# Sum of squares for the norms: eight TensorE matmuls, or a strided VectorE sum and one matmul

## The chip, the cores and the metric

The kernel runs on one core of a Trainium2 chip. The metric is the device time of one launch in microseconds (us). A core has TensorE (PE in the rows, its weight loads PEld), VectorE (DVE), ScalarE (ACT), GpSimd (POOL), the queue that issues transfers (SP), and 16 DMA engines. TensorE runs at one of two clock levels, 2.4 GHz (shown as 1.00) and 1.2 GHz (0.50).

## What is computed

Two layers of a transformer trunk for 1024 prompt tokens and 32 sample tokens, width 1024, all in fp32. Cut to what matters here, a layer is

```
h  = rms_norm(x, g_pre) * (1 + scale) + shift        # NPRE1, then NPRE2 before the MLP
x  = x + gate * rms_norm(mixer(h) @ w_out, g_post)   # NPOST1
x  = x + gate * rms_norm(relu(h @ w_up)**2 @ w_down, g_post)   # NPOST2

def rms_norm(x, g):
    r = rsqrt(mean(x * x, axis=-1) + eps)
    return x * r * g
```

Scale, shift and gate come from a product of silu(c) with w_ada (called the modulation below). So each layer has four norms over the 1024 features of each token.

## The kernel before

Activations are kept with features on the 128 partitions: a tile such as `xr`, `y` or `sq` is [128, 8, 1056], eight feature tiles ("k tiles") for 1056 tokens. The tokens are worked in three column blocks c = 0, 1, 2 of 352 each. The mean over features is thus a sum over partitions and over the eight k tiles. For one norm and one block the steps are:

- ACT squares the block into `sq` (`pre_sq`, line 555, or `post_sq`, line 567).
- PE multiplies each of the eight k tiles of `sq` by `onesd`, the 128 by 128 matrix of 1/D, and adds up in PSUM (`mean`, line 1399). The result is the mean, on every partition.
- ACT takes Ln and Exp of it into `rb` (`norm_rb`, lines 547 and 549).
- DVE multiplies by `rb`. For NPRE that is `pre_rms` into `th` (line 957), then `pre_affine` (line 966); ACT copies the rounded high part to `hh` (`pre_hi`), and DVE leaves the rest in `hl` (`pre_lo`, line 974). For NPOST it is `post_norm`: `y` times `rb` (line 983), then the sum with the residual into `xr` (line 988).

All matrix products are done as three products of high and low parts (lines 1371 to 1373). The order on each engine is written out by hand and kept by semaphores; an engine goes through its program in order. Around the norms it is so:

- NPRE1, at the start of a layer: PE does the eight modulation blocks (`modulate`, line 1405) two at a time and a `mean` after blocks 1, 3 and 5. SP stores `xr` to DRAM, one transfer for each block c (`x_kept`, line 355), behind the transfer of the eighth block of w_ada, which waits until PE has done the fourth modulation block. `pre_rms` of block c waits for that store, as `th` lies where `xr` does:

```
dve.wait_ge(sm("rb_ok"), idx + 1)
dve.wait_ge(sm(f"x_saved{c}"), (l * 2 + pn + 1) * 16)
```

- NPOST1 and NPRE2: the output projection ends with four groups of products for each column block. `mean` of block 0 and 1 stand after a group of the next block, that of block 2 and the three of NPRE2 behind the last group. DVE does `post_norm` three times, then `pre_rms`, `pre_affine` and `pre_lo`, and the MLP's first product waits for `pre_lo` of block 0.
- NPOST2: in the last MLP step 24 down products (q = 0 to 23, eight for each column block) are added into `y` by DVE (line 1349). `mean` of block 0 and 1 stand after q = 13 and q = 21, and `post_norm` of block 0 behind the add of q = 20.

Of the kernel before, what the change touches and what calls it, by code (L numbers as in the profile page):

```python
# [15 lines left out]
ALU = mybir.AluOpType  # L16
ACT = mybir.ActivationFunctionType
AX = mybir.AxisListType
F32 = mybir.dt.float32
# [3 lines left out]
P = 128  # L23
D = 1024
KT = D // P
# [3 lines left out]
CH = TOK // NCH  # L29
# [43 lines left out]
def build(nc, a):  # L73
    ctx = ExitStack()
    with ctx:
        base = 16512

        def at(name, shape, dt, off):
            return nc.alloc_sbuf_tensor_at(name, shape, dt, offset=base + off)
# [16 lines left out]
        mt = o + 2 * FM  # L96
        r_t = [at(f"r_t{i}", [P, CH], F32, mt + i * CH * 4) for i in range(2)]
        u_t = [at(f"u_t{i}", [P, CH], F32, mt + (2 + i) * CH * 4) for i in range(2)]
        rb = [at(f"rb{i}", [P, CH], F32, mt + 5632 + i * CH * 4) for i in range(2)]

        qs = at("qs", [P, 4, TOK], F32, o)
        ks = at("ks", [P, TOK], F32, o + 16896)
# [109 lines left out]
        def sm(name):  # L212
            if name not in S:
                S[name] = sem(name)
            return S[name]
# [715 lines left out]
        def _(dve):  # L931
# [12 lines left out]
            def split_lo(l, n, n0=None):  # L944

                w = w_size(n)
                dve.wait_ge(sm("w_hi"), (l * NW + n + 1) if n0 is None else n0 + 1)
                dve.tensor_tensor(wl[n % 2][:, 0:w], raw[n % 2][:, 0:w], wh[n % 2][:, 0:w].bitcast(F32), ALU.subtract).then_inc(sm("w_lo"), 1)  # L948

            def pre_rms(l, nu, c):  # L950

                pn = 0 if nu == NPRE1 else 1
                cs = slice(c * CH, (c + 1) * CH)
                idx = l * 12 + nu * 3 + c
                dve.wait_ge(sm("rb_ok"), idx + 1)
                dve.wait_ge(sm(f"x_saved{c}"), (l * 2 + pn + 1) * 16)
                dve.tensor_tensor(th[:, :, cs], xr[:, :, cs], rb[(nu * 3 + c) % 2][:, None, :].broadcast_to([P, KT, CH]), ALU.mult).then_inc(sm("nt_ok"), 1)
# [18 lines left out]
            def post_norm(l, nu, c):  # L976

                pn = 0 if nu == NPOST1 else 1
                cs = slice(c * CH, (c + 1) * CH)
                idx = l * 12 + nu * 3 + c  # L980
                x_in = xf if nu == NPOST1 else xr
                dve.wait_ge(sm("rb_ok"), idx + 1)
                dve.tensor_tensor(y[:, :, cs], y[:, :, cs], rb[(nu * 3 + c) % 2][:, None, :].broadcast_to([P, KT, CH]), ALU.mult).then_inc(sm("nt_ok"), 1)
                dve.wait_ge(sm("nt_ok"), idx + 1)
                dve.wait_ge(sm("x_loaded"), l * 32 + 16 * (pn + 1))
                for k in range(KT):
                    for (c0, c1, s_) in stream_pieces(c):
                        ins = dve.scalar_tensor_tensor(out=xr[:, k, c0:c1], in0=y[:, k, c0:c1], scalar=coef[:, 2 * pn + 1, k, s_:s_ + 1],
                                                       in1=x_in[:, k, c0:c1], op0=ALU.mult, op1=ALU.add)
                ins.then_inc(sm("x_ready"), 1)  # L990
# [7 lines left out]
                ins.then_inc(sm("coef_ok"), 1)  # L998

            with dve.Fori(0, DEPTH) as l:  # L1000
                pre_rms(l, NPRE1, 0)
                pre_rms(l, NPRE1, 1)
                pre_rms(l, NPRE1, 2)
                split_lo(l, 0)
# [293 lines left out]

                split_lo(l, W_WO0 + 2)
                split_lo(l, W_WO0 + 3)  # L1300
                post_norm(l, NPOST1, 0)
                post_norm(l, NPOST1, 1)
                post_norm(l, NPOST1, 2)
                pre_rms(l, NPRE2, 0)
                pre_affine(l, NPRE2, 0)
                split_lo(l, W_MLP0)
                pre_lo(l, NPRE2, 0)
                pre_rms(l, NPRE2, 1)
# [9 lines left out]
                def mlp_step(m, last):  # L1318
                    mm = dve.snap(l * MSTEPS + m)
                    n0 = dve.snap(l * NW + W_MLP0 + m * 4)  # L1320

                    def u_square(q):
                        dve.wait_ge(sm("u_relu"), mm * 12 + q + 1)
                        dve.wait_ge(sm("u_ok"), mm * 12 + max(0, q - 1))
                        dve.tensor_tensor(u_t[q % 2][:, :], r_t[q % 2][:, :], r_t[q % 2][:, :], ALU.mult).then_inc(sm("u_sq"), 1)  # L1325

                    def u_lo(q):
                        t, cs = hidden(q)
                        dve.wait_ge(sm("u_hi"), mm * 12 + q + 1)
                        dve.tensor_tensor(ul[:, t, cs], u_t[q % 2][:, :], uh[:, t, cs].bitcast(F32), ALU.subtract).then_inc(sm("u_ok"), 1)  # L1330

                    split_lo(l, W_MLP0 + 1, n0 + 1)
                    for q in range(12):
                        if q == 6:
                            split_lo(l, W_MLP0 + 2, n0 + 2)
                        u_square(q)
                        if q >= 1:
                            u_lo(q - 1)
                    u_lo(11)
                    dve.wait_ge(sm("d_add"), mm * 24)  # L1340
                    for q in range(24):
                        if q == 0:
                            split_lo(l, W_MLP0 + 3, n0 + 3)
                        if q == 14 and not last:
                            split_lo(l, W_MLP0 + 4, n0 + 4)
                        kt, c = (q % 8, q // 8) if last else (q // 3, q % 3)
                        cs = slice(c * CH, (c + 1) * CH)
                        dve.wait_ge(sm("d_mm"), mm * 24 + q + 1)
                        dve.tensor_tensor(y[:, kt, cs], ps[:, DB[last][q], 0:CH], y[:, kt, cs], ALU.add).then_inc(sm("d_add"), 1)  # L1349
                        if last and q == 20:  # L1350
                            post_norm(l, NPOST2, 0)

                with dve.Fori(0, MSTEPS - 1) as m:
                    mlp_step(m, False)
                mlp_step(MSTEPS - 1, True)
                post_norm(l, NPOST2, 1)
                post_norm(l, NPOST2, 2)

# [9 lines left out]
        def _(pe):  # L1368
# [24 lines left out]
            def mean(l, nu, c):  # L1393

                idx, s = l * 12 + nu * 3 + c, (nu * 3 + c) % 2
                pe.wait_ge(sm("sq_ok"), idx + 1)
                pe.wait_ge(sm("ln_ok"), idx - 1 if nu * 3 + c else idx)
                for k in range(KT):
                    ins = pe.matmul(ps[:, 4 + s, 0:CH], onesd[:, :], sq[:, k, c * CH:(c + 1) * CH], start=(k == 0), stop=(k == KT - 1))  # L1399
                ins.then_inc(sm("mean_ok"), 1)  # L1400

            def modulate(out, w):

# [11 lines left out]
            with pe.Fori(0, DEPTH) as l:  # L1415
# [330 lines left out]
                def mlp_step(m, last):  # L1746
                    mm = pe.snap(l * MSTEPS + m)
                    n0 = pe.snap(l * NW + W_MLP0 + m * 4)
                    for q in range(12):
                        b, j, c = up_group(q)  # L1750
                        if q % 6 == 0:
                            pe.wait_ge(sm("w_lo"), n0 + b + 1)
                        if q < 6:
                            pe.wait_ge(sm("h_ok"), l * 6 + 4 + c)
                        pe.wait_ge(sm("u_relu"), mm * 12 + max(0, q - 3))
                        for k in range(KT):
                            ins = step(W_MLP0 + b, ps[:, q % 4, 0:CH], b, j, slice(c * CH, (c + 1) * CH), k, KT, hh, hl)
                        ins.then_inc(sm("u_mm"), 1)
                        if q % 6 == 5:
                            pe.wait_ge(sm("d_add"), mm * 24)  # L1760
                            free_slots(7)
                    for q in range(24):

                        b, j, c = ((q // 4) % 2, q % 4, q // 8) if last else (q // 12, (q // 3) % 4, q % 3)
                        if q % 12 == 0 or last:
                            pe.wait_ge(sm("w_lo"), n0 + b + 3)
                        if q < 3 or last:
                            pe.wait_ge(sm("u_ok"), mm * 12 + 8 + 2 * c)
                        if last:
                            pe.wait_ge(sm("u_relu"), mm * 12 + 12)  # L1770
                        pe.wait_ge(sm("d_add"), mm * 24 + max(0, q - 3))
                        for k in range(HG):
                            ins = step(W_MLP0 + 2 + b, ps[:, DB[last][q], 0:CH], b, j, slice(c * CH, (c + 1) * CH), k, HG, uh, ul)
                        ins.then_inc(sm("d_mm"), 1)
                        if q % 12 == 11 and not last:

                            free_slots(0)
                        if last and q in (13, 21):
                            mean(l, NPOST2, q // 8 - 1)

                with pe.Fori(0, MSTEPS - 1) as m:
# [78 lines left out]
```

## Time and profile before

| | |
|---|---|
| Time of the kernel, median of 3 runs | 3364.75 us (3364.65 to 3367.96) |
| Span of the profiled execution, first to last instruction | 3359.8 us |
| PE busy | 3110.2 us, 93% of the span |
| DVE busy | 1394.0 us, 41% |
| ACT busy | 991.6 us, 30% |
| The 24 means on PE | 132.4 us in 384 records, two for each fp32 matmul |

The profiled execution's own time is its span and the launch around it; the median of the timed runs stands 4.95 us above the span. A share of busy time is a mean over stages with different limits, so the stages around the norms are read one by one. In rows of a timeline the columns are start in us, duration in us, engine, line, operation, tiles (out<-in), and in brackets the idle time before the row and what ended it. "x16" is a count of instructions merged into the row.

### The profile page before, as it was taken

The page shows a single profiled execution, that of the slowest core. Times are in us where ns is not written, and L with a number is a line of the kernel's source. Part 1 is how long each engine was busy: PE and PEld are TensorE (multiplying, and loading weights), DVE is VectorE, ACT ScalarE, POOL GpSimd, SP SyncE. Part 2 cuts the span into 40 slices and gives each one's busy share as a digit, 9 for nine tenths or more (in the row PEclk, how much of TensorE's full clock was granted, in tenths as well). Part 3 has the DMA queues.
Part 4 walks back from the last instruction along what each step waited for, and adds up shares of the span by engine and source line. Part 5 has one row for each costly group of instructions (what it writes and reads, how often), then busy time and mean ns, then how long its engine had stood idle before and what let it go on. Part 6 is the DMA issues. An engine that isn't in the chain of part 4 may idle for free.

```text
span 3359.8 us, 48658 instructions
## 1 busy us (share of the span) xinstructions
PE 3110.2 (93%) x18895; PEld 2793.0 (83%) x18895; DVE 1394.0 (41%) x2502; ACT 991.6 (30%) x1879; POOL 26.2 (1%) x24
## 2 busy tenths in 40 slices
PE   7998988779799999999989989887897999999997
PEld 4998557659699999999859975566596999999997
DVE  3114646741643333333451246477217333333334
ACT  3222445632322212111231234366224111122121
POOL 0000000000000000000000000000000000000000
PEclk8999898879899999999999979788698999999999
DMA  7111220002111111111341113100211111111111
GB/s 251 51 52 55 88 89 2 16 26 102 65 51 49 39 50 42 45 50 38 125 136 51 42 52 126 51 2 15 78 67 60 51 50 37 50 43 45 50 58 71
DMA packets 155830, 203.29 MB, mean 61 GB/s; under 512 B 8352, under 2 KB 131280, under 8 KB 155152
## 3 DMA queue, kind: packets, MB, share of 16 engines
q1 hardware_dynamic: 155680, 201.27, 17.8%
q8 instruction: 96, 1.57, 0.2%
q14 instruction: 54, 0.44, 0.0%
HBM read 170.45 MB, written 31.00 MB: 60 GB/s over the span
## 4 chain that ended last, share of the span: by engine, by line
PE 85%; DVE 7%; issue 4%; ACT 3%; DMA 0%; POOL 0%; DVEq 0%; SPq 0%; ACTq 0%; POOLq 0%
PE ps L1371 22%; PE ps L1373 21%; PE ps L1372 21%; PE ps L1405 5%; PE ps L1399 3%; PE ps L1626 2%; DVE st L1188 1%; PE ps L1603 1%; PE ps L1533 1%; PE ps L1411 1%; PE ps L1542 1%; DVE th L966 1%; DVE ptl L1208 1%; PE ps L1532 1%; PE ps L1590 1%
## 5 line engine op out<-in xcount | busy, mean ns | idle before, releaser
L1371 PE MATMUL ps<-hh,wh 128*128 128x352 f32 x2304 | 755.0, 328 | 44.3 <-DVE hl L974 42.8
L1373 PE MATMUL ps<-hh,wl 128*128 128x352 f32 x2304 | 747.0, 324 | 0.0
L1372 PE MATMUL ps<-hl,wh 128*128 128x352 f32 x2304 | 745.3, 323 | 0.0
L1371 PE MATMUL ps<-uh,wh 128*128 128x352 f32 x1536 | 499.1, 325 | 1.0 <-ACT r_t L902 1.0
L1372 PE MATMUL ps<-ul,wh 128*128 128x352 f32 x1536 | 493.0, 321 | 0.0
L1373 PE MATMUL ps<-uh,wl 128*128 128x352 f32 x1536 | 492.8, 321 | 0.0
L1371 PEld LDWEIGHTS ps<-hh,wh 128*128 128x128 f32 x2304 | 437.7, 190 | 46.8 <-DVE hl L974 34.3
L1372 PEld LDWEIGHTS ps<-hl,wh 128*128 128x128 f32 x2304 | 439.3, 191 | 0.4
L1373 PEld LDWEIGHTS ps<-hh,wl 128*128 128x128 f32 x2304 | 437.7, 190 | 0.0
L1349 DVE TENSOR_TENSOR y<-ps,y 128x352 f32<-128x352 f32 x384 | 198.2, 523 | 435.1 <-PE ps L1373 435.1
L948 DVE TENSOR_TENSOR wl<-raw,wh 128x2048 fp32r<-128x2048 f32 (+1 forms) x90 | 206.2, 2291 | 380.5 <-ACT wh L506 380.5
L506 ACT ACTIVATE wh<-raw 128x2048 fp32r<-128x2048 f32 (+1 forms) x90 | 172.1, 1912 | 582.0 <-PE ps L1721 574.6
L1371 PEld LDWEIGHTS ps<-uh,wh 128*128 128x128 f32 x1536 | 288.6, 188 | 1.7 <-ACT r_t L902 1.2
L1372 PEld LDWEIGHTS ps<-ul,wh 128*128 128x128 f32 x1536 | 288.9, 188 | 0.4
L1373 PEld LDWEIGHTS ps<-uh,wl 128*128 128x128 f32 x1536 | 288.1, 188 | 0.0
L1325 DVE TENSOR_TENSOR u_t<-r_t 128x352 f32<-128x352 f32 x192 | 100.6, 525 | 448.4 <-ACT r_t L902 447.2
L902 ACT ACTIVATE r_t<-ps 128x352 f32<-128x352 f32 x192 | 88.9, 464 | 518.5 <-PE ps L1373 518.5
L1371 PE MATMUL ps<-wh,hh 128*128 128x256 f32 (+1 forms) x720 | 208.3, 289 | 0.0
L1372 PE MATMUL ps<-wl,hh 128*128 128x256 f32 (+1 forms) x720 | 204.0, 283 | 0.0
L1373 PE MATMUL ps<-wh,hl 128*128 128x256 f32 (+1 forms) x720 | 203.1, 282 | 0.0
L1603 PE MATMUL ps<-ident,pbuf 128*128 128x128 f32 x576 | 106.2, 316 | 58.5 <-DVE ptl L1208 58.2
L1399 PE MATMUL ps<-sq,onesd 128*128 128x352 f32 x384 | 132.4, 505 | 19.8 <-ACT sq L567 12.5
(239 smaller groups left out, 4185.6 us busy)
## 6 DMA issues: line engine op xcount, KB each, us to landing
ada_v<-w_ada SPq DMA_DIRECT2D x32, 1024.0 KB, 5.3
raw<-w_up SPq DMA_DIRECT2D x32, 1024.0 KB, 5.2
raw<-w_down SPq DMA_DIRECT2D x32, 1024.0 KB, 4.9
x_kept<-xr SPq DMA_DIRECT2D x12, 1408.0 KB, 7.7
ada_w<-w_ada SPq DMA_DIRECT2D x16, 1024.0 KB, 7.6
raw<-w_in SPq DMA_DIRECT2D x16, 1024.0 KB, 5.0
xf<-x_kept SPq DMA_DIRECT2D x2, 4224.0 KB, 13.6
xr<-x_kept SPq DMA_DIRECT2D x2, 4224.0 KB, 13.6
```

Of the source, the lines that this page charges most:

```text
L506: return act.activation(out, in_, ACT.Copy, **kw)
L902: act.activation(r_t[q % 2][:, :], ps[:, q % 4, 0:CH], ACT.Relu).then_inc(sm("u_relu"), 1)
L948: dve.tensor_tensor(wl[n % 2][:, 0:w], raw[n % 2][:, 0:w], wh[n % 2][:, 0:w].bitcast(F32), ALU.subtract).then_inc(sm("w_lo"), 1)
L1325: dve.tensor_tensor(u_t[q % 2][:, :], r_t[q % 2][:, :], r_t[q % 2][:, :], ALU.mult).then_inc(sm("u_sq"), 1)
L1349: dve.tensor_tensor(y[:, kt, cs], ps[:, DB[last][q], 0:CH], y[:, kt, cs], ALU.add).then_inc(sm("d_add"), 1)
L1371: pe.matmul(out, w_hi, m_hi, start=start and k == 0, stop=False)
L1372: pe.matmul(out, w_hi, m_lo, start=False, stop=False)
L1373: return pe.matmul(out, w_lo, m_hi, start=False, stop=stop and k == nk - 1)
L1399: ins = pe.matmul(ps[:, 4 + s, 0:CH], onesd[:, :], sq[:, k, c * CH:(c + 1) * CH], start=(k == 0), stop=(k == KT - 1))
L1405: ins = pe.matmul(out, sc[:, :, k], w[:, k * 256:(k + 1) * 256], start=(k == 0), stop=(k == KT - 1), skip_group_check=True)
L1603: ins = pe.transpose(ps[:, 4 + g % 2, (kb - k0) * P:(kb - k0 + 1) * P], pbuf[e % 2][:, kb * P:(kb + 1) * P], ident[:, :])
L1626: ins = pe.matmul(out, wv[:, kb, vsl], mv, start=False, stop=(kb == 2 * J + 1 and wv is fvl), skip_group_check=True)
```

## The change

A new function `sum_tiles` on DVE adds the eight k tiles of a block of squares into `ssum` [128, 352], reading `sq` with the k axis innermost. PE's `mean` waits for it and does one matmul. Twelve calls of `sum_tiles` per layer are put into DVE's program, and two means of NPOST2 stand two groups later in PE's.

```
+        ssum = [at(f"ssum{i}", [P, CH], F32, mt + i * CH * 4) for i in range(2)]
...
+            def sum_tiles(l, nu, c):
+
+                idx, s = l * 12 + nu * 3 + c, (nu * 3 + c) % 2
+                dve.wait_ge(sm("sq_ok"), idx + 1)
+                if nu * 3 + c >= 2:
+                    dve.wait_ge(sm("mean_ok"), idx - 1)
+                dve.tensor_reduce(ssum[s][:, :], sq[:, :, c * CH:(c + 1) * CH].rearrange("p k n -> p n k"), AX.X, ALU.add).then_inc(sm("ssum_ok"), 1)
...
+                sum_tiles(l, NPRE1, 0)
+                sum_tiles(l, NPRE1, 1)
                 pre_rms(l, NPRE1, 0)
+                sum_tiles(l, NPRE1, 2)
                 pre_rms(l, NPRE1, 1)
                 pre_rms(l, NPRE1, 2)
...
+                sum_tiles(l, NPOST1, 0)
                 post_norm(l, NPOST1, 0)
+                sum_tiles(l, NPOST1, 1)
                 post_norm(l, NPOST1, 1)
+                sum_tiles(l, NPOST1, 2)
+                sum_tiles(l, NPRE2, 0)
                 post_norm(l, NPOST1, 2)
+                sum_tiles(l, NPRE2, 1)
                 pre_rms(l, NPRE2, 0)
                 pre_affine(l, NPRE2, 0)
+                sum_tiles(l, NPRE2, 2)
                 split_lo(l, W_MLP0)
...
+                        if last and q in (12, 20):
+                            sum_tiles(l, NPOST2, q // 8 - 1)
                         if last and q == 20:
                             post_norm(l, NPOST2, 0)
...
                 mlp_step(MSTEPS - 1, True)
+                sum_tiles(l, NPOST2, 2)
                 post_norm(l, NPOST2, 1)
                 post_norm(l, NPOST2, 2)
...
-                pe.wait_ge(sm("sq_ok"), idx + 1)
+                pe.wait_ge(sm("ssum_ok"), idx + 1)
                 pe.wait_ge(sm("ln_ok"), idx - 1 if nu * 3 + c else idx)
-                for k in range(KT):
-                    ins = pe.matmul(ps[:, 4 + s, 0:CH], onesd[:, :], sq[:, k, c * CH:(c + 1) * CH], start=(k == 0), stop=(k == KT - 1))
-                ins.then_inc(sm("mean_ok"), 1)
+                pe.matmul(ps[:, 4 + s, 0:CH], onesd[:, :], ssum[s][:, :], start=True, stop=True).then_inc(sm("mean_ok"), 1)
...
-                        if last and q in (13, 21):
+                        if last and q in (15, 23):
                             mean(l, NPOST2, q // 8 - 1)
```

DVE's program at the start of a layer (NPRE1), before:

```order
L957 TENSOR_TENSOR th<-xr,rb_62 128x8x352
L955 REGISTER_ALU
L957 TENSOR_TENSOR th<-xr,rb_63 128x8x352
L955 REGISTER_ALU
L957 TENSOR_TENSOR th<-xr,rb_62 128x8x352
```

and with the change, where the lines are 10 higher and `TENSOR_REDUCE` is `sum_tiles`:

```order
L958 TENSOR_REDUCE ssum_64<-sq 128x352
L955 REGISTER_ALU
L958 TENSOR_REDUCE ssum_65<-sq 128x352
L966 ISA
L967 TENSOR_TENSOR th<-xr,rb_62 128x8x352
L955 REGISTER_ALU
L958 TENSOR_REDUCE ssum_64<-sq 128x352
L967 TENSOR_TENSOR th<-xr,rb_63 128x8x352
L967 TENSOR_TENSOR th<-xr,rb_62 128x8x352
```

The third sum stands behind the first `pre_rms`, which waits for a store of `xr`; before, DVE had nothing to do here for PE's means.

DVE's program behind the output projection, with the change, from the second `post_norm` of NPOST1 on (`L993` and `L998`, before `L983` and `L988`):

```order
L993 TENSOR_TENSOR y<-y,rb_62 128x8x352
L998 SCALAR_TENSOR_TENSOR xr<-y,coef,xf 128x352 x8
L955 REGISTER_ALU
L958 TENSOR_REDUCE ssum_65<-sq 128x352
L955 REGISTER_ALU
L958 TENSOR_REDUCE ssum_64<-sq 128x352
L993 TENSOR_TENSOR y<-y,rb_63 128x8x352
```

Two sums now stand between the second and the third `post_norm`, and two more between the third and the first `pre_lo`; before, the `post_norm` calls followed each other and `pre_rms` came next.

DVE's program at the end of the last MLP step (NPOST2), with the change, from the add of q = 23 on:

```order
L1368 TENSOR_TENSOR y<-ps,y 128x352
L955 REGISTER_ALU
L958 TENSOR_REDUCE ssum_65<-sq 128x352
L993 TENSOR_TENSOR y<-y,rb_62 128x8x352
L998 SCALAR_TENSOR_TENSOR xr<-y,coef,xr 128x352 x8
L993 TENSOR_TENSOR y<-y,rb_63 128x8x352
```

The sum of block 2 now stands ahead of the `post_norm` of block 1; before, that `post_norm` followed the add at once.

## Rows read from the trace of the kernel before

**Rows 1.** The page: the chain that ended last, shares of the span by engine.

```profile
PE 85%; DVE 7%; issue 4%; ACT 3%; DMA 0%; POOL 0%; DVEq 0%; SPq 0%; ACTq 0%; POOLq 0%
```

**Rows 2.** The page's groups: instructions, busy us, mean ns, idle before.

```profile
L1399 PE MATMUL ps<-sq,onesd 128*128 128x352 f32 x384 | 132.4, 505 | 19.8 <-ACT sq L567 12.5
```

**Rows 3.** The chain that ended last, 810 to 910 us: start, us, what.

```profile
839.32 4.73 PE ps L1399 x16
...
859.36 4.73 PE ps L1399 x16
...
874.97 12.59 PE ps L1399 x32
```

**Rows 4.** Timeline of layer 0's start: PE, then SP and DVE.

```profile
21.44 10.00 PE L1405 MATMUL ps<-ada_w,sc 128*2 128x256 f32 x32 [2.98 <-DMA ada_w<-w_ada]
...
36.30 7.07 PE L1405 MATMUL ps<-ada_w,sc 128*2 128x256 f32 x32
43.30 5.00 PE L1399 MATMUL ps<-sq,onesd 128*128 128x352 f32 x16
...
60.16 7.07 PE L1405 MATMUL ps<-ada_w,sc 128*2 128x256 f32 x32
...
44.57 6.08 SPq L355 DMA_DIRECT2D x_kept<-xr  x3
...
54.02 3.09 DVE L957 TENSOR_TENSOR th<-xr,rb 128x2816 f32<-128x2816 f32 x1 [47.91 <-DMA x_kept<-xr]
```

**Rows 5.** Windows of 4 us: busy by engine, then granted clock, DMA share, GB/s.

```profile
24.00:28.00 4.00, 4.00 (x12) 1.25 (x11) 0.00 (x0) 0.00 (x0) 0.00 (x0) 0.57 1.09 382
...
36.00:40.00 4.00, 4.00 (x20) 1.48 (x19) 0.00 (x0) 3.49 (x3) 0.00 (x0) 1.00 0.00 0
```

**Rows 6.** Timeline of ACT and DVE behind layer 0's output projection.

```profile
832.17 2.56 ACT L567 ACTIVATE sq<-y 128x2816 f32<-128x2816 f32 x1
...
849.40 3.09 DVE L983 TENSOR_TENSOR y<-y,rb 128x2816 f32<-128x2816 f32 x1 [28.73 <-ACT rb L549]
852.53 4.06 DVE L988 SCALAR_TENSOR_TENSOR xr<-y,coef,xf 128x352 f32<-128x352 f32 x8
869.47 3.09 DVE L983 TENSOR_TENSOR y<-y,rb 128x2816 f32<-128x2816 f32 x1 [12.89 <-ACT rb L549]
...
883.96 3.09 DVE L983 TENSOR_TENSOR y<-y,rb 128x2816 f32<-128x2816 f32 x1 [7.30 <-ACT rb L549]
887.09 5.09 DVE L988 SCALAR_TENSOR_TENSOR xr<-y,coef,xf 128x320 f32<-128x320 f32 x16
...
904.86 3.09 DVE L974 TENSOR_TENSOR hl<-th,hh 128x2816 fp32r<-128x2816 f32 x1 [0.41 <-ACT hh L506]
```

**Rows 7.** Timeline, end of layer 0's MLP to layer 1's modulation: DVE, ACT, PE, SP.

```profile
1658.26 0.52 DVE L1349 TENSOR_TENSOR y<-ps,y 128x352 f32<-128x352 f32 x1 [1.38 <-PE ps L1373]
...
1682.91 5.09 DVE L988 SCALAR_TENSOR_TENSOR xr<-y,coef,xr 128x320 f32<-128x320 f32 x16
1710.13 3.09 DVE L957 TENSOR_TENSOR th<-xr,rb 128x2816 f32<-128x2816 f32 x1 [22.13 <-DMA x_kept<-xr]
...
1683.27 4.99 ACT L555 ACTIVATE sq<-xr 128x2816 f32<-128x2816 f32 x2 [3.52 <-issue]
...
1699.56 5.00 PE L1399 MATMUL ps<-sq,onesd 128*128 128x352 f32 x16
...
1716.42 7.07 PE L1405 MATMUL ps<-ada_w,sc 128*2 128x256 f32 x32
```

**Rows 8.** DVE's groups with shapes apart: busy us, mean ns, idle before.

```profile
L1188 DVE TENSOR_REDUCE st<-ps 128x1 f32<-128x1024 f32 x16 | 19.5, 1220 | 3.0 <-PE ps L1592 2.9
...
L1198 DVE TENSOR_SCALAR pbuf<-pbuf,st 128x1024 f32<-128x1024 f32 x16 | 12.1, 754 | 0.6
...
L1198 DVE TENSOR_SCALAR pbuf<-pbuf,st 128x128 f32<-128x128 f32 x16 | 4.6, 286 | 0.6
L1188 DVE TENSOR_REDUCE st<-ps 128x1 f32<-128x128 f32 x16 | 4.5, 284 | 0.0
```

## The prediction

> **What bounds the kernel now.** I read the chain that ended last first. PE holds 85% of it [rows 1], so time taken from PE mostly counts, unless something else ends a wait in its place. Then the group of the mean's line: 384 records, 132.4 us, idle before it only 19.8 [rows 2]. One mean of eight matmuls takes 4.73 us in the chain where nothing holds PE back [rows 3], so one matmul in place of eight should take 0.6 and save 4.1, 24 times: 99 us if all of it counted. But three kinds of places must be read apart.
>
> At a layer's start PE does modulation pairs and means back to back: a pair 7.07 us, a mean 5.00 [rows 4]. DVE stands idle for 47.91 us there, and what ends its wait is the store of `xr`, at 54.02 [rows 4]. The DMA engines are no bound of this place: they moved nothing from 36 to 40 us [rows 5].
>
> Behind the output projection it turns. DVE waits 12.89 us and then 7.30 us for ACT's `rb`, that is for PE's means; from 883.96 to the end of the first `pre_lo` at 907.95 (904.86 plus 3.09) it works with a gap of 0.41 [rows 6], and the MLP's first product needs that `pre_lo`. So DVE is the path there, and every sum put into that stretch counts in full. At the end of the last MLP step DVE does `post_norm` of three blocks and ends at 1688.00 (1682.91 plus 5.09) [rows 7].
>
> **The price of one strided sum.** Call it d. No row shows DVE reading single elements that lie far apart; here consecutive elements lie 4224 bytes apart (1056 tokens of 4 bytes). The nearest operation is the reduction from PSUM, whose elements are neighbours: 284 ns for 128 elements and 1220 for 1024 [rows 8], so 1.045 ns for each further element, and for 2816 elements 0.284 + 2688 x 1.045 ns = 3.1 us. Below that lies the rate of an operation with one source that reads neighbours from SBUF: 286 and 754 ns [rows 8], 0.52 ns per element, which gives 1.7 us. The upper end, an estimate from the reduction's rows, is two elements' time for each: 0.28 + 2688 x 2.09 ns = 5.9 us. I take 4.5, the middle between 3.1 and 5.9: the two rates of the rows differ by two, so the rate hangs on how the data lie, and this read lacks what both rows have, a neighbour next.
>
> The Trainium skill (Vector Engine (DVE) Microarchitecture Reference, section 5.2, Measured stream behaviour on trn2) states 1.73 ns per column for an operation with one source hopping 4 KiB at every element. By that, as an estimate, d would be about 5.0 us and the sum below +33, some 3398 us; no row of this trace shows such a read, so this stays beside the sum.
>
> **The path, place by place.** Two prices serve throughout. A mean on PE is now 0.6. A pair of modulation blocks that follows a wait costs 10.00 instead of 7.07: the granted clock was 0.57 in 24 to 28 us, behind a wait of 2.98, and 1.00 later [rows 4, 5]. So a mean and a pair after a wait cost 0.6 + 10.0 = 10.6.
>
> *Layer 0's start.* Sums 0 and 1 lie on an idle DVE while PE does the first pair (21.44 to 31.4), so mean 0 and 1 are free to go. The second pair ends at 31.4 + 0.6 + 7.1 = 39.1 instead of 43.3, the store of `xr` follows it from 44.57 to 40.3, and the first `th` from 54.02 to 49.7. The third sum is queued behind this `th` (the order's first listing), so it ends at 49.7 + 3.1 + d = 57.3. PE had reached its third mean at 39.1 + 0.6 + 7.1 = 46.8: a new wait of 10.5 us, on DVE and behind it on DMA. Then 10.6: 67.9, against 67.2 before (60.16 plus 7.07). **+0.7**; what the means gave is given back.
>
> *Behind the output projection, each layer.* Mean 0: squares end at 834.7 [rows 6], the sum at 839.2, PE comes at 839.3 [rows 3]; 4.1 won. `post_norm` 0 starts at 849.40 - 4.1 = 845.3 and lasts 7.2 (849.40 to 856.6), so sum 1 ends at 852.5 + 4.5 = 857.0, while PE comes to mean 1 at 859.36 - 4.1 = 855.3: it waits 1.7, and 4.1 - 1.7 = 2.4 is won, 6.5 in all. `post_norm` 1 starts at 869.47 - 6.5 = 863.0 and ends at 870.2. From here DVE never waits: `rb` for its next steps is ready, since squares, mean and Ln/Exp pass under the other sums. It has the old work, 907.95 - 883.96 = 24.0 with the gap of 0.41 gone (23.6), and four sums: 870.2 + 23.6 + 18.0 = 911.8. Against 907.95: **+3.9**, twice. The third mean's wait of 7.30 and the 6.5 are spent on 18 us of sums. After `pre_lo` 0 the order is as before, so the shift is carried on.
>
> *From layer 0's last MLP step to layer 1's modulation.* The add of q = 20, at 1658.26, comes 4.1 earlier, as only one shortened mean stands ahead of it, and ends at 1654.7. The first sum, behind q = 12, delays adds by 4.5 us, which four PSUM banks ahead of them take up. Then on DVE: sum 1 to 1659.2, `post_norm` 0 (7.2) 1666.4, three adds 1667.9. ACT squares block 2 in 2.56 [rows 6], 1670.4; sum 2 to 1674.9; `post_norm` 1 (7.2) and 2 (8.2) to 1690.3, **+2.3** against 1688.0. In layer 1 this is the end of the kernel's work but for output copies. In layer 0 the next layer's first sum comes after it: DVE's loop jump (ACT shows 3.52 us of issue at 1683.27 [rows 7]; I take 2, between nothing and that) and 4.5 give 1696.8. PE, which had done the first pair early, waits there: a mean and a pair after a wait, 1707.4, where the second pair had ended at 1699.6 before [rows 7]: 7.8 late. The store and the first `th` move with it, 1710.13 to 1717.9, and the third sum, queued behind that `th`, ends at 1717.9 + 3.1 + 4.5 = 1725.5. Another 10.6: 1736.1 against 1723.5 (1716.42 plus 7.07). **+12.6**.
>
> Sum: 0.7 + 3.9 + 12.6 + 3.9 + 2.3 = +23.4 us. It is made on an execution with a span of 3359.8; the median of the timed runs stands 4.95 above, and I put the shift on that: 3364.75 + 23.4 = 3388.2.
>
> By the same steps d = 3.1 gives -0.7 - 3.1 + 7.0 - 3.1 - 0.5 = -0.4; d = 1.7 gives -2.1 - 8.5 + 1.3 - 8.5 - 3.3 = -21; d = 5.9 gives 2.1 + 12.2 + 18.6 + 12.2 + 5.9 = +51. So about 17 us for each us of d.
>
> **The rivals.** A measurement of this kernel can tell about 0.2%, 6.7 us, from no change.
>
> 1. The read runs at the reduction's own rate, d = 3.1: 3364, no change. For it: the reduction is the same operation, with one source [rows 8]; against it: it reads neighbours there.
> 2. Faster: the sum reads from SBUF at the pair rate, d = 1.7, 3344. It decides for faster below d = 2.7, where 17 us per us make 6.7. Against it: the reduction rows take 1220 ns where the pair-rate row takes 754 [rows 8], though from PSUM. The Trainium skill (VectorE: DVE Perf Modes, The perf-mode tier table) also lists this operation at its base rate only, and the row agrees: 1220 ns.
> 3. Every element pays at least double, d = 5.9 or more: 3416 and up. PE's new waits would then show at all four kinds of places. The Trainium skill (SBUF — State Buffer, Specifications) has a penalty where accesses do not stay in one 16-byte line, which is the case here at each element; no run here shows its size.
> 4. All of PE's 99 us counts, as PE has 85% of the chain: 3266. Against it: DVE's idle time before the third `post_norm` is 7.30 where 18 us of sums go in.
>
> **How the numbers follow.** The forecast (d between 3.8 and 5.5, 3376 to 3408) gets 0.5, rival 1 0.2, rival 2 0.06, rival 3 0.21, rival 4 0.03. Faster is rivals 2 and 4, 0.09; same is rival 1, 0.2; slower the forecast and rival 3, 0.71. The range reaches from 3356, in the low part of rival 1, to 3424, past d = 5.9; less than 2 in 10 is left out. The likeliest case's own range is 3376 to 3408.
>
> **What would show it.** The reduction's row: 24 instructions of d each. The first `th` at 49.7 us, and PE's third mean waiting about 10 us for DVE there, at half the granted clock behind it. The first `pre_lo` behind the projection ending 4 us later, with no wait of DVE from the second `post_norm` on. Layer 1's second modulation pair ending late by 8 us. I am wrong above all if d lies elsewhere, or if DVE's order leaves the third sum at a layer's start earlier than I think, which would take some 10 us off each start.

## The result and the profile after

The changed kernel takes 3386.95 us (median of 4 runs, 3384.14 to 3394.18), against 3364.7 us of the kernel before (4 runs on the same chip). The ratio is 1.0074, with a 95% interval of 1.0059 to 1.0088: slower by three quarters of a per cent. The forecast was 3388.

The page of the profile after gives busy time by engine, the shares of the chain that ended last, and the group of the mean's line (instructions, busy us, mean ns, idle before).

```profile
PE 3027.8 (89%) x18559; PEld 2737.8 (81%) x18559; DVE 1505.0 (44%) x2526; ACT 991.7 (29%) x1879; POOL 26.2 (1%) x24
...
PE 79%; DVE 12%; issue 4%; ACT 3%; DMA 1%; POOL 0%; SPq 0%; DVEq 0%; ACTq 0%; POOLq 0%
...
L1420 PE MATMUL ps<-ssum,onesd 128*128 128x352 f32 x48 | 29.5, 708 | 133.1 <-DVE ssum L958 132.7
```

Against [rows 1] and [rows 2], PE's share of the chain went from 85% to 79% and DVE's from 7% to 12%. The mean has 48 records instead of 384 and is busy 29.5 us instead of 132.4. So PE lost 103 us of work, and in its place stands idle time of 133.1 us, nearly all of it for the sum.

The view of the tile `ssum` gives the sum's shortest, median and longest ns, and the stretch in which the 24 lie.

```profile
L958 DVE TENSOR_REDUCE ssum<-sq x24: 4872/5012/5330, 21.2 to 3356.7; 128x352 f32<-128x2816 f32 x24
```

**Layer 0's start**, the timeline of PE and then of DVE (start us, us, engine, line, shapes, idle before and its releaser):

```profile
57.93 1.54 PE L1420 MATMUL ps<-ssum,onesd 128*128 128x352 f32 x2 [10.58 <-DVE ssum L958]
59.40 8.25 PE L1425 MATMUL ps<-ada_w,sc 128*2 128x256 f32 x32
...
49.99 3.09 DVE L967 TENSOR_TENSOR th<-xr,rb 128x2816 f32<-128x2816 f32 x1 [18.92 <-DMA x_kept<-xr]
53.00 4.88 DVE L958 TENSOR_REDUCE ssum<-sq 128x352 f32<-128x2816 f32 x1
```

The answer to [rows 4]: the first `th` comes at 49.99 instead of 54.02, and PE's third mean, which waited for nothing before, waits 10.58 us for the sum queued behind that `th`. The third pair ends at 67.65 instead of 67.23.

**Behind layer 0's output projection**, DVE, with "..." for rows of the old work, which wait for nothing from 877.36 on:

```profile
838.59 5.33 DVE L958 TENSOR_REDUCE ssum<-sq 128x352 f32<-128x2816 f32 x1 [14.09 <-ACT sq L569]
...
857.31 5.15 DVE L958 TENSOR_REDUCE ssum<-sq 128x352 f32<-128x2816 f32 x1
870.26 3.09 DVE L993 TENSOR_TENSOR y<-y,rb 128x2816 f32<-128x2816 f32 x1 [7.80 <-ACT rb L551]
...
877.36 9.82 DVE L958 TENSOR_REDUCE ssum<-sq 128x352 f32<-128x2816 f32 x2
...
895.22 5.01 DVE L958 TENSOR_REDUCE ssum<-sq 128x352 f32<-128x2816 f32 x1
...
903.27 3.08 DVE L976 TENSOR_SCALAR th<-th,coef,mod 128x352 f32<-128x352 f32 x8
906.26 4.98 DVE L958 TENSOR_REDUCE ssum<-sq 128x352 f32<-128x2816 f32 x1
...
913.34 3.10 DVE L984 TENSOR_TENSOR hl<-th,hh 128x2816 fp32r<-128x2816 f32 x1
```

The wait of 7.30 before the third `post_norm` in [rows 6] is gone, and four sums stand in the path. The first `pre_lo` ends at 916.44 instead of 907.95.

**End of layer 0's MLP and layer 1's modulation**, DVE and then PE:

```profile
1695.76 5.09 DVE L998 SCALAR_TENSOR_TENSOR xr<-y,coef,xr 128x320 f32<-128x320 f32 x16
1700.77 9.83 DVE L958 TENSOR_REDUCE ssum<-sq 128x352 f32<-128x2816 f32 x2
...
1705.69 1.54 PE L1420 MATMUL ps<-ssum,onesd 128*128 128x352 f32 x2 [7.17 <-DVE ssum L958]
1707.16 8.68 PE L1425 MATMUL ps<-ada_w,sc 128*2 128x256 f32 x32
...
1734.38 1.54 PE L1420 MATMUL ps<-ssum,onesd 128*128 128x352 f32 x2 [10.74 <-DVE ssum L958]
1735.85 8.00 PE L1425 MATMUL ps<-ada_w,sc 128*2 128x256 f32 x32
```

Against [rows 7], PE waits twice here for a sum, 7.17 and 10.74 us; the last of these pairs ends at 1743.85 instead of 1723.49.

Set side by side, the same instructions of the two traces give the lateness that each place adds: +0.4 at layer 0's start, +5.6 from behind layer 0's projection into the MLP (4.7 of it by the first `pre_lo`), +10.9 from the last MLP step to layer 1's modulation, +5.5 behind layer 1's projection, +3.4 at the end, 25.9 in all. Another 7.2 us arise in the long stretches that the change does not touch. The profiled execution of after, at 3394.18, lies 7.2 us above its own median, and that of before, its span of 3359.8 with 1.8 for the launch, some 3 us below its own. So these 7.2 us and about 3 of the 25.9 are put down to the two executions, which no run here separates, and 25.9 is to be set beside the 22 of the medians.

### The profile page after: what moved, and what is told of

It reads as the page before. It is cut to its first block, busy times and chain, and to the rows that moved or that the text cites. A ratio compares the mean times of both kernels' runs of the same rounds, so it can differ in the third digit from the quotient of the medians.

```text
span 3392.4 us, 48030 instructions
## 1 busy us (share of the span) xinstructions
PE 3027.8 (89%) x18559; PEld 2737.8 (81%) x18559; DVE 1505.0 (44%) x2526; ACT 991.7 (29%) x1879; POOL 26.2 (1%) x24
## 4 chain that ended last, share of the span: by engine, by line
PE 79%; DVE 12%; issue 4%; ACT 3%; DMA 1%; POOL 0%; SPq 0%; DVEq 0%; ACTq 0%; POOLq 0%
PE ps L1393 21%; PE ps L1395 20%; PE ps L1394 20%; PE ps L1425 5%; DVE ssum L958 3%; PE ps L1646 2%; DVE st L1201 1%; DVE xr L998 1%; PE ps L1623 1%; PE ps L1553 1%; DVE y L993 1%; PE ps L1431 1%; PE ps L1562 1%; DVE th L976 1%; DVE ptl L1221 1%
## 5 line engine op out<-in xcount | busy, mean ns | idle before, releaser
L1420 PE MATMUL ps<-ssum,onesd 128*128 128x352 f32 x48 | 29.5, 708 | 133.1 <-DVE ssum L958 132.7
```

## The experiments

**1. Is it the form of the read?** The strided sum becomes three additions of halves, whose elements are neighbours:

```diff
-dve.tensor_reduce(ssum[s], sq[:, :, cs].rearrange("p k n -> p n k"), AX.X, ALU.add)
+dve.tensor_tensor(sq[:, 0:4, cs], sq[:, 0:4, cs], sq[:, 4:8, cs], ALU.add)
+dve.tensor_tensor(sq[:, 0:2, cs], sq[:, 0:2, cs], sq[:, 2:4, cs], ALU.add)
+dve.tensor_tensor(ssum[s], sq[:, 0, cs], sq[:, 1, cs], ALU.add)
```

> The sum of the eight k tiles as three additions of neighbouring elements (4 tiles onto 4, 2 onto 2, 1 onto 1) in the same place of every order. From the rows of DVE additions (3.09 us for 2816 elements, 0.52 for 352) one sum should take about 3.0 us instead of 5.0. Theory A (the time follows the length of the sum through the places where DVE, or PE waiting for DVE, is the path): about 17 us less for each us of the sum by the prediction's steps, so 24 to 34 us less than the changed kernel, 3353 to 3363, level with the kernel before. Theory B (the loss is PE's lower granted clock after its matmuls were taken away): PE does the same as in the changed kernel, so 3380 to 3390. Theory C (the operation, not the addresses, is slow): would also be shortened here.

Measured: 3353.38 us (3351.97 to 3356.59), ratio 0.9971 (0.996 to 0.9982), so faster than before. The groups of DVE (busy us, mean ns, idle before):

```profile
L959 DVE TENSOR_TENSOR sq<-sq 128x1408 f32<-128x1408 f32 x24 | 38.9, 1619 | 50.3 <-ACT sq L569 33.4 <-ACT sq L557 16.9
L961 DVE TENSOR_TENSOR sq<-sq 128x704 f32<-128x704 f32 x24 | 21.4, 892 | 0.8
L963 DVE TENSOR_TENSOR ssum<-sq 128x352 f32<-128x352 f32 x24 | 12.6, 525 | 0.8
```

A sum now takes 1619 + 892 + 525 ns, 3.04 us in place of 5.01, and the kernel is 33.6 us shorter than the change: 17 us for each us of the sum, the slope that the prediction worked out. So the form of the read decides between a gain of 10 us and a loss of 22. Not all of the 10 us come from PE's shorter means, though. Behind the projection, the first `pre_affine` of NPRE2 changes too:

```profile
889.43 4.00 DVE L981 TENSOR_SCALAR th<-th,coef,mod 128x352 f32<-128x352 f32 x8
```

In before it takes 7.02 us in each layer, so 3 us of the gain in each layer are this row's; what held it in before is the subject of experiment 9.

**2. The sums alone.** The sums run on DVE as in the change, but PE does its eight matmuls of the squares as before and nothing reads the sums:

```diff
-pe.wait_ge(sm("ssum_ok"), idx + 1)
-pe.matmul(ps[...], onesd, ssum[s], start=True, stop=True)
+pe.wait_ge(sm("sq_ok"), idx + 1)
+for k in range(KT):
+    pe.matmul(ps[...], onesd, sq[:, k, cs], start=(k == 0), stop=(k == KT - 1))
```

> The kernel before with DVE's twelve strided sums per layer added, and nobody reading them; PE does its eight matmuls per mean as before, at its old places. Theory A: the sums stand on DVE's path behind the output projection (about +12 us in each layer), at the end of the last MLP step (+7 in layer 1, +3 in layer 0 as PE goes on), and cost about 1 at layer 0's start: about +36, 3395 to 3405, more than the whole change, as PE's gain is missing. Theory B (lower PE clock, not DVE): PE's work is that of before, so 3360 to 3370.

Measured: 3395.95 us (3393.36 to 3398.95), ratio 1.0095 (1.008 to 1.011). The granted clock over the span:

```profile
core 0: 3397.2 us, clock 0.932
```

It is nearly that of before, 0.937; the change has 0.916. PE has all its old work here, and the kernel is even slower than the change. So the loss needs no PE that does less and is granted less; the sums in DVE's program alone make it.

**3. The four sums on the path undone.** For the third block of NPOST1 and the three of NPRE2, the means are PE's again:

```diff
-sum_tiles(l, NPOST1, 2)
-sum_tiles(l, NPRE2, 0)
-sum_tiles(l, NPRE2, 1)
-sum_tiles(l, NPRE2, 2)
```

> The changed kernel with four of the twelve sums of a layer undone, those that stand between the second post_norm and the first pre_lo behind the output projection (third of NPOST1, all of NPRE2): PE does eight matmuls on the squares there, DVE nothing. Theory A (there DVE is the path and each of those sums counts in full, less the wait for PE that comes back): from the rows of after, the second post_norm ends at 877.5, squares, PE's slow mean and Ln/Exp to 884.6, and 24 us of DVE to the end of the first pre_lo at 908.6 instead of 916.4: about 8 us in each layer, 3368 to 3374. Theory B (lower clock of PE): the matmuls warm PE there too, but the MLP's start is all it could help, 1 to 2 us each, 3382 to 3386.

Measured: 3372.76 us (3372.08 to 3374.43), ratio 1.0028 (1.0017 to 1.004). DVE behind the projection:

```profile
882.03 3.09 DVE L996 TENSOR_TENSOR y<-y,rb 128x2816 f32<-128x2816 f32 x1 [6.15 <-ACT rb L552]
...
902.93 3.09 DVE L987 TENSOR_TENSOR hl<-th,hh 128x2816 fp32r<-128x2816 f32 x1 [0.42 <-ACT hh L509]
```

DVE's wait for `rb` before the third `post_norm` is back, 6.15 us, and the first `pre_lo` ends at 906.02, 10.4 earlier than in the change; 1.6 of that had come by the second `post_norm` (868.70 for 870.26). The first `pre_affine` is back as well at 7.03 us, as in before. These 8 of 24 sums cost 14 us of the whole.

**4. What PE's saving is worth.** The sums are read, and PE multiplies the summed tile eight times, with a scale of 1/8 in the logarithm behind it:

```diff
-pe.matmul(ps[...], onesd, ssum[s], start=True, stop=True)
+for k in range(KT):
+    pe.matmul(ps[...], onesd, ssum[s], start=(k == 0), stop=(k == KT - 1))
...
-act.activation(rb[s], ps[...], ACT.Ln, bias=epst[:, 0:1])
+act.activation(rb[s], ps[...], ACT.Ln, bias=epst[:, 0:1], scale=1.0 / KT)
```

> The changed kernel with PE multiplying the summed tile eight times over (and Ln scaling by 1/8), so that the waits and the order are those of the change and PE's work is that of before; the result is the same. Theory A (PE's saving is real at the first two means of each place, and at the third it is hidden or spent on DVE's sums): about 10 us more at layer 0's start, 15 at layer 1's, 12 behind each output projection, 6 at the end: 3430 to 3445. Theory D (DVE's sums alone set the time, PE's saving counts nowhere): 3385 to 3395.

Measured: 3451.07 us (3448.04 to 3454.16), ratio 1.0263 (1.0249 to 1.0277), above the expected stretch. PE at layer 0's start:

```profile
60.73 7.68 PE L1421 MATMUL ps<-ssum,onesd 128*128 128x352 f32 x16 [6.54 <-DVE ssum L958]
```

A mean of eight behind a wait takes 7.68 us, where it took 5.00 without one [rows 4]. The group of all means:

```profile
L1421 PE MATMUL ps<-ssum,onesd 128*128 128x352 f32 x384 | 148.3, 550 | 103.7 <-DVE ssum L958 103.3
```

Against this kernel the change is 64 us shorter, and its means are busy 119 us less (29.5 against 148.3): about half of what PE saves there counts. Between experiment 2 and this one PE does the same number of matmuls; new are its wait for the sums and the order that goes with it (the sums wait for earlier means, and two means of NPOST2 stand two groups later): together 55 us. Taken in this order, the change is +32 for the sums on DVE, about +55 for PE waiting for them, and -64 for PE's shorter means.

**5. The price of the read itself.** Behind the kernel's work, nine forms run four times each on an idle core; the kernel's whole time says nothing here.

```diff
+tensor_reduce(ssum, y[:, :, 0:CH].rearrange("p k n -> p n k"))                    # L1397
+tensor_reduce(ssum, flat[:, 0:2816].rearrange("p (n k) -> p n k", k=8))           # L1398
+tensor_reduce(ssum, flat[:, 0:5632]..., every 2nd element)                        # L1399
+tensor_reduce(ssum[:, 0:256], flat[:, 0:8192]..., every 4th element)              # L1400
+tensor_reduce(ssum, flat[:, 0:8192], 8 rows 4096 bytes apart)                     # L1401
+tensor_reduce(ssum, y[:, 0:2, 0:CH].rearrange("p k n -> p n k"))                  # L1402
+tensor_copy(big, y[:, :, 0:CH].rearrange("p k n -> p n k"))                       # L1403
+tensor_copy(big, y[:, :, 0:CH])                                                   # L1404
+tensor_tensor(big, y[:, 0:4, 0:CH], y[:, 4:8, 0:CH], ALU.add)                     # L1405
```

> The changed kernel with, after its last work, nine forms of DVE instruction, each four times and alone, on fp32 data: the strided reduction as it is (8 elements 4224 bytes apart per output), the same over neighbours, over every second and every fourth element, 4096 bytes apart, over two tiles instead of eight, a copy in the strided order and in the plain one, and an addition of four tiles onto four. Theory A (the price is the address step): the strided reduction 4.9 us, neighbours about 3.1, every second element between, the strided copy also well over 3 us, the addition 1.6. Theory C (the operation with eight elements per output is slow): neighbours also about 4.9. The time as a whole says nothing here.

Measured, DVE's groups behind the work, shapes apart (busy us, mean ns, idle before):

```profile
L1401 DVE TENSOR_REDUCE ssum<-y 128x352 f32<-128x2816 f32 x4 | 19.5, 4881 | 0.1
L1397 DVE TENSOR_REDUCE ssum<-y 128x352 f32<-128x2816 f32 x4 | 19.5, 4879 | 0.1
L1400 DVE TENSOR_REDUCE ssum<-y 128x256 f32<-128x2048 f32 x4 | 15.0, 3738 | 0.1
L1398 DVE TENSOR_REDUCE ssum<-y 128x352 f32<-128x2816 f32 x4 | 12.3, 3086 | 0.1
L1399 DVE TENSOR_REDUCE ssum<-y 128x352 f32<-128x2816 f32 x4 | 12.3, 3086 | 0.1
L1403 DVE COPY xf<-y 128x2816 f32<-128x2816 f32 x4 | 10.3, 2568 | 0.1
L1404 DVE COPY xf<-y 128x2816 f32<-128x2816 f32 x4 | 6.5, 1627 | 0.1
...
L1402 DVE TENSOR_REDUCE ssum<-y 128x352 f32<-128x704 f32 x4 | 3.6, 894 | 0.1
```

Over neighbours the reduction takes 3.09 us, just what the prediction worked out from [rows 8]; over elements 4096 or 4224 bytes apart, 4.88. So the operation is not to blame, its addresses are. Two of the expectations missed: every second element costs nothing more, and the copy in strided order is far below 3 us.

**6. The third sum ahead of the first `pre_rms`** at a layer's start:

```diff
-pre_rms(l, NPRE1, 0)
 sum_tiles(l, NPRE1, 2)
+pre_rms(l, NPRE1, 0)
```

> The changed kernel with the third sum of NPRE1 put ahead of the first pre_rms, which waits for the store of xr; nothing else. Theory A: PE's wait of 10.58 us ahead of its third mean goes, and the modulation ends about 12 us earlier; what is late next is the rounded copy of the first w_in block, behind which ACT takes the last modulation rows out, so about 6 us are won at each layer's start: 3373 to 3377. Rival (that wait is hidden behind the store and the load anyway): no change, 3384 to 3390.

Measured: 3380.71 us (3376.91 to 3382.08), ratio 1.0049 (1.0035 to 1.0062), about half of what was expected. PE and ACT at layer 0's start:

```profile
46.95 7.07 PE L1425 MATMUL ps<-ada_w,sc 128*2 128x256 f32 x32
...
60.15 1.91 ACT L508 ACTIVATE wh<-raw 128x2048 fp32r<-128x2048 f32 x1 [6.87 <-DMA raw<-w_in]
61.96 1.00 ACT L508 ACTIVATE mrow4b<-ps 2x1024 f32<-2x1024 f32 x1
```

PE's wait of 10.58 is gone and its pair ends at 54.0 instead of 67.65. But ACT's copy of the second row group, `mrow4b`, is queued behind the split of a weight that lands only at 60.1, and the modulation comes 5 us earlier, not 10 or more. The prediction named the order of this sum as costing some 10 us per start; half of it is the weight's. The median falls by 6.2 us for the two starts, so not all of these 5 us reach the end.

**7. A mix.** The sums, as additions, only where DVE is idle or cheap (NPRE1, and the first two blocks of both post norms), the third NPRE1 sum ahead of `pre_rms`, and eight matmuls for the other five means of a layer:

```diff
+SUMMED = [(NPRE1, 0), (NPRE1, 1), (NPRE1, 2), (NPOST1, 0), (NPOST1, 1), (NPOST2, 0), (NPOST2, 1)]
...
+if (nu, c) in SUMMED:  one matmul of ssum
+else:                  eight matmuls of sq
```

> Sums only where PE is the path, in three additions of neighbours: all three of NPRE1 (the third ahead of the first pre_rms), the first two of NPOST1 and of NPOST2; eight matmuls on the squares at the other five means. Theory A: against the kernel with additions everywhere (3353) about 5 us more won behind each output projection, 3 at each layer's start, 2.5 at the end of each MLP: 3328 to 3336. Rival (the sums' place doesn't matter once they are short): 3350 to 3356.

Measured: 3343.08 us (3340.45 to 3345.27), ratio 0.9942 (0.9928 to 0.9955), between the two expectations. Two bounds stayed: the copy `mrow4b` at layer start, at 62.16, and DVE's wait for the third mean:

```profile
869.85 3.09 DVE L1001 TENSOR_TENSOR y<-y,rb 128x2816 f32<-128x2816 f32 x1 [6.00 <-ACT rb L552]
```

**8. The mix with three changes of order**: ACT copies `mrow4b` ahead of the weight's split, DVE does the first `pre_lo` of a layer ahead of the second `pre_affine`, and the first `post_norm` of NPOST2 stands behind the last adds.

```diff
-split_hi(l, 0)
 rows_evac(1)
+split_hi(l, 0)
...
-            if last and q == 20:
-                post_norm(l, NPOST2, 0)
...
+post_norm(l, NPOST2, 0)
```

> The kernel of mixed sums with two orders changed around them: at a layer's start ACT takes the last modulation rows out ahead of the rounded copy of the first w_in block, and DVE splits that block behind the first pre_affine; at the end of the last MLP step DVE does the first post_norm behind the last three adds instead of ahead of them. Theory A (what is late next at a layer's start is that copy, and the adds of the last step stand behind the post_norm): 6 to 7 us more at each layer's start and about 2 at each end: 3312 to 3320. Rival (the load of w_in itself is the bound): 3326 to 3334.

Measured: 3329.01 us (3328.1 to 3329.98), ratio 0.9898 (0.9883 to 0.9913). That misses the expected 3312 to 3320 and lies in the stretch of the rival, that the load of the weight is the bound. The step from the mix is 14 us, where 16 to 18 were expected, and the mix itself had come out higher. ACT and DVE at layer 0's start:

```profile
54.92 1.01 ACT L509 ACTIVATE mrow4b<-ps 2x1024 f32<-2x1024 f32 x1 [0.86 <-PE ps L1434]
...
58.69 3.09 DVE L975 TENSOR_TENSOR th<-xr,rb 128x2816 f32<-128x2816 f32 x1 [1.98 <-DMA x_kept<-xr]
...
68.62 3.09 DVE L992 TENSOR_TENSOR hl<-th,hh 128x2816 fp32r<-128x2816 f32 x1 [0.42 <-ACT hh L509]
```

The copy `mrow4b` stands at 54.92 instead of 62.16. What DVE waits for last ahead of the modulation is now the store of `xr`, for the third `th` at 58.69, and the first `pre_lo` starts at 68.62. So at this place the trace points to the store as the bound, and not to the load that the rival named.

**9. The zeroing of `y`.** The list of places in the result left something open: sums of 5.0 us should have cost more behind the projection than the +4.7 seen there. The kernel before holds a row that the prediction had not read, GpSimd's, beside the first `pre_affine` of NPRE2 (timeline of POOL and DVE):

```profile
892.30 7.14 POOL L500 MEMSET y<- 128x8448 f32 x1 [402.15 <-DVE xr L988]
895.22 7.02 DVE L966 TENSOR_SCALAR th<-th,coef,mod 128x352 f32<-128x352 f32 x8
```

Of the instructions of `L966` in short windows (span, DVE's busy time and how many it had under way, granted clock, DMA share, GB/s):

```profile
899.00:899.50 0.50, 0.50 (x1) 0.50 0.00 0
899.50:900.00 0.50, 0.50 (x3) 0.50 0.00 0
900.00:901.00 1.00, 1.00 (x4) 0.50 0.00 0
```

In before, the eight instructions of this `pre_affine` take 7.02 us; in the change 3.08, at 903.27. One instruction stands until 899.5, and the zeroing ends at 892.30 + 7.14 = 899.44; then the others follow fast. Three kernels move the zeroing behind the third `pre_affine`, in before, in the change and in the mix of experiment 8:

```diff
-wait_apart(pool, ("zero_ok", 1), ("x_ready", l * 6 + 6))
+wait_apart(pool, ("zero_ok", 1), ("h_full", l * 6 + 6))
 pool.memset(y[:, :, :], 0.0)
```

> Here the kernel before is kept, and GpSimd's zeroing of y waits for the third pre_affine of NPRE2 in place of the third post_norm, so that it no longer runs beside the first pre_affine. Theory P: the first pre_affine lasts 7.02 us there, where the second lasts 3.07, because its first instruction stands until the 7.14 us of the zeroing are over. By P the first pre_affine falls to about 3.1, everything behind it comes 3.9 us earlier in each layer, and the time falls by about 8 us, from 3364 to 3355 to 3358. Rival Q: the long instruction has another cause in the same microseconds (the store of xr, TensorE at half clock), then it stays near 7 and the time within 2 us of the kernel before.

> The change, with the zeroing of y moved in the same way. Theory P: with the sums in DVE's program the zeroing already ran out under a sum and a pre_rms, so nothing is left to win: 3384 to 3390, the change as it stands. From e9 to this run the change then costs about 30 us in place of 22: 8 us of the sums' cost had been paid with the hidden zeroing. Rival Q': the sums' place has nothing to do with it; then this run gains as much as e9 does, 3378 to 3382.

> The mix with its order changed, with the zeroing of y moved too. There the first pre_affine lasts 7.03 us again. Theory P: 3329 less 8 us, 3319 to 3323. Rival: the mean of the next block on TensorE or hi's split on ScalarE is the next to be late, and only half comes, 3324 to 3327.

Measured on one chip: before with it 3353.7 us (3351.8 to 3358.89), ratio 0.9976 (0.9967 to 0.9985); the change with it 3388.31 (3385.82 to 3391.51), ratio 1.0078 (1.0064 to 1.0092); the mix with it 3317.26 (3315.49 to 3319.95), ratio 0.9866 (0.9851 to 0.9881). In the first of them, DVE and then POOL:

```profile
899.39 3.07 DVE L966 TENSOR_SCALAR th<-th,coef,mod 128x352 f32<-128x352 f32 x8
905.08 3.09 DVE L974 TENSOR_TENSOR hl<-th,hh 128x2816 fp32r<-128x2816 f32 x1 [0.42 <-ACT hh L506]
...
922.04 7.15 POOL L500 MEMSET y<- 128x8448 f32 x1 [428.64 <-DVE th L966]
```

The `pre_affine` falls to 3.07 us, while TensorE is at 0.50 and the DMA engines busy there as before (DMA share 0.68 from 900 to 902); before gains 8 us and the change nothing. So the zeroing was what held DVE, and the change had hidden it under its sums for free. Without that gift the change costs 3388.31 - 3353.7 = 34.6 us; against the kernel before as it was, 3361.92 on this chip, it costs 26.4.

Experiments 2 and 4 have the zeroing hidden too (`pre_affine` 3.07 and 3.08 us), so the sums' +32 of experiment 2 would be some 40 without it, an estimate. And the additions of experiment 1, at 3353.38 on another chip, are level with the kernel before once its zeroing is moved; of their 10 us about 6, an estimate from the `pre_affine` of 4.00 in two layers, are the zeroing's.

The Trainium skill (SBUF — State Buffer, SBUF: two separate sides) describes a pair of ports that VectorE and GpSimd share under an exclusive lock: the loser blocks for the whole instruction of the other. The trace agrees, with the one instruction that stands until 899.5.

The mix gained 12 us against the 8 expected, measured on two chips; by the ratios to before it is 11. In the two traces the stretch to the first `pre_lo` behind the projection gives 4.0 and 4.2 us, and 2.5 arise in layer 1's attention, which the edit does not touch. It is the fastest of all kernels here, 45 us below before.

## Why the prediction was right in sum, and where it missed

**The sum's price, d.** Taken as 4.5, measured 5.01 (4.87 to 5.33). It was the middle of two bounds, with no row of such a read, so that it came within a tenth is luck. This is the term that was mis-sized: by the prediction's own 17 us per us it should have made +32. The estimate of 5.0 that stood beside the sum, from the Trainium skill (Vector Engine (DVE) Microarchitecture Reference, section 5.2, Measured stream behaviour on trn2), fits the price: 1.73 ns per column there, 4879 ns for 2816 elements here. But the +33 that it gave is not the 22 measured; the largest single term between them is the zeroing of the next point, 8 us by experiment 9.

**Behind the projection, "it has the old work, 24.0 with the gap of 0.41 gone".** This step failed. Those 24.0 us held 3.9 us in which DVE stood still for GpSimd's zeroing, and the sum put ahead of `pre_affine` covered it. Two other things went against it. The second `post_norm` was to start at 863.0; it starts at 870.26, less the 3.8 us of lateness carried into this stretch, 866.4. The sums ahead of it are longer by 1.5 together, and behind PE's wait the granted clock falls to half, so that the product between the mean and ACT's `rb` runs longer. PE's second mean in the timeline:

```profile
862.51 0.86 PE L1420 MATMUL ps<-ssum,onesd 128*128 128x352 f32 x2 [2.20 <-DVE ssum L958]
```

And windows of 2 us around it (span, PE, PEld, DVE, ACT, POOL busy, granted clock, DMA share, GB/s):

```profile
860.00:862.00 2.00, 0.31 (x2) 0.02 (x1) 2.00 (x1) 0.46 (x1) 0.00 (x0) 1.00 1.05 394
862.00:864.00 2.00, 1.49 (x7) 1.28 (x8) 0.46 (x1) 0.00 (x0) 0.00 (x0) 0.99 0.19 70
864.00:866.00 2.00, 2.00 (x9) 2.00 (x8) 0.00 (x0) 0.00 (x0) 0.00 (x0) 0.50 0.03 8
866.00:868.00 2.00, 2.00 (x11) 2.00 (x10) 0.00 (x0) 0.00 (x0) 0.00 (x0) 0.66 0.00 0
```

The clock is still granted in full while PE waits, and is 0.50 from 864 to 866; in the kernel before, where PE does not wait here, it is 1.00 from 858 to 868. From the end of the sum (862.46) to `post_norm` are 7.8 us, where the prediction had 6.0. So the late `post_norm` adds 3.4, the four longer sums in the path 1.8, and the covered zeroing takes 3.9; with 0.5 less in the rest that is 0.8 us more than the +3.9 of the prediction, +4.7. That DVE is the path here and never waits after the second `post_norm` held.

**Layer 0's start.** +0.4 against +0.7. The mechanism held to the microsecond: `th` at 49.99 for 49.7, a wait of 10.58 for 10.5. The sum was longer by 0.4, and the mean and the pair behind the wait took 9.7 us together, not 10.6.

**From the last MLP step to layer 1's modulation.** +10.9 against +12.6. `post_norm` ends 3.4 later instead of 2.3, since both sums there are longer. The loop jump of 2 us on DVE does not exist: the next layer's sum starts at 1700.77, as `post_norm` ends (1695.76 plus 5.09). The pairs behind a wait cost 8.68 and 8.00, not the 10.00 of [rows 4]: that row's pair began at the low clock and had nothing ahead of it, while here the two matmuls of the mean, 1.54 us, run first. With the mean counted that is 0.5 and 1.1 us less than the 10.6 of the sum. **The end**: +3.4 against +2.3, again the sums.

So 3388 for 3387 is better than its steps, and that it is so close is luck: a price too low by a tenth was made up by a stall that had not been seen, a loop jump that isn't there and pairs that were priced too dear.

**The rivals.** No change (d = 3.1) and faster (d = 1.7) fell with the read at 4.88 us on an idle core. Double price (d of 5.9) was too high. That all of PE's 99 us count falls too, though more of PE's saving counts than the +23 might suggest: 64 us in experiment 4.

## What to carry to other kernels

Before a reduction is moved to another engine, look at the address step of its inner axis and at what that engine's queue holds at each place: the same sum gained 10 us as additions of neighbours and lost 22 as a strided read, and even of the 10 some 6 were a stall elsewhere that the sums covered. And before a stretch of an engine is taken as old work, ask of each row why it lasts so long where its twin takes half: a stall inside an instruction is counted as busy, and any work put ahead of it may hide it.

## What the runs showed of the hardware

- The reduction's price by address step (fp32, idle core): neighbours and every second element 3086 ns for 2816 elements, 1.10 ns each; every fourth 3738 for 2048, 1.83 each; 4 KiB steps 4881 for 2816, 1.73 each. Two tiles read in alternation, 4224 bytes apart, cost 894 for 704, 1.27 each with the instruction's fixed part, the time that the same operation would take on neighbours (284 + 576 x 1.045 ns by [rows 8], 0.89 us). The Trainium skill (SBUF — State Buffer, Specifications (TRN2)) asks for at least two accesses to each 16-byte line and charges the step to a new one; the step from 8 to 16 bytes, where the price rises, agrees, while the two alternating tiles, at the rate of neighbours, do not show it.
- In the change the same sum takes 5.30 to 5.33 us at the six places where it runs beside PE's products (838.59 is one), and 4.88 where PE waits for it (53.00). What makes the difference no run isolates.
- A VectorE `TENSOR_SCALAR` of one source stood for 4 us beside a GpSimd MEMSET of 7.14 us; the sums and the `TENSOR_TENSOR`s of two sources beside the same MEMSET kept their times (5.01 us at 895.22 for the sum in the change, 3.08 at 892.10 for the `pre_rms` in before).
